# Moving the second gate item's low weights to h's first chunk, spreading the gate splits, and an earlier band bias product

## The chip, the cores and the metric

The kernel runs on one core of a Trainium2 chip. The metric is the device time of one execution in microseconds (us), the median of a few runs. A profiled execution gives the trace from which all rows below are taken; its own time is a little off the median, as the table further down shows.

## The reference

One layer of a streaming encoder on 2048 tokens of width 1024, in float32. Cut to what matters here:

```python
h = rms_norm(x, norm_mix_g)
qa, ka, va, qb, kb, vb, gates = split(h @ w_in)          # gates: 2 * 1024 channels
ya = swa_sink_attention(qa, ka, va, ..., rel_bias)        # 64-token chunks, window 128, 8 query heads
yb = stick_breaking_attention(qb, kb, vb)                 # 8 heads, causal
gate = sigmoid(gates + b_gate)
merged = gate[0] * (ya @ w_proj_a) + gate[1] * (yb @ w_proj_b)
x = x + merged @ w_out
x = x + hierarchical_moe(rms_norm(x, norm_ffn_g), ...)
```

`rel_bias` is a table lookup by distance, the same for every chunk.

## The kernel before

All matrix products run in float32r with the operands split in a high and a low part and three passes (hi*hi, lo*hi, hi*lo), which is the helper at lines 54 to 56. ScalarE (ACT) rounds the high part, VectorE (DVE) subtracts to get the low part.

The program is a row of blocks with a barrier between them. Three matter here.

**Norm and values** (`norm_and_values`) leaves the normalised h, transposed, in SBUF as four chunks of 512 tokens, each with a high and a low half (`h0_hi`, `h0_lo` ... `h3_lo`, 2 MB each).

**Projection and banded attention** (`projection_and_banded_attention`). PE computes 56 units; unit m is weight tile m // 4 (14 tiles of 128 columns) times chunk m % 4, 24 matmuls of 128x512. Units 0 to 23 (FIRST = 24) are stored to `projF`; units 24 to 55 are the heads of the second attention, stored to `qk_hi` and `qk_lo`. ACT's `take(m)` evicts unit m from two PSUM buffers in turn, so PE cannot begin unit m before `take(m-2)`. The other engines have more on their lists beside the units, in program order:

- The 16 tiles of gate weights are split once and kept in DRAM (`wg_d`). SP loads a raw tile (`load_gate`, line 425) into one of two buffers, ACT rounds it (`round_gate`, line 599), DVE subtracts (`split_gate`, line 715), SP stores both halves (`keep_gate`, line 430) and loads the tile after next. Item i has its place behind unit i + 2 on all three queues, so items 0 to 15 stand behind units 2 to 17. The buffers are those of the banded attention (`q`, `s`, `e`, `pT`), so the attention's first load on GpSimd (POOL) and the steps of ACT and DVE that follow wait until every kept gate tile has landed (`gate_kept`).
- The band's bias row is one small matmul (line 841) behind unit 3. DVE waits for it in `tab_steps` (line 648), ahead of everything else on its list; POOL then writes it to DRAM and reads it back skewed.
- From unit 22 on the banded attention runs between half units, in 16 steps n = 0 to 15. Its first step needs POOL's `load(0)` (lines 512 to 515), ACT's `squares(0)` (line 560), POOL's `split_squares(0)` (line 519) and then PE's `sums(0)` (line 783), which stands between the two halves of unit 23. Steps n carry units 26 + 2n and 27 + 2n.
- At the end, when chunks 1 and 2 of h have been used for the last time (units 53 and 54), SP loads what the next block begins with into their place: q, the keys' high and low parts, and the weights of gate item 1. q and keys are each two DMAs of 64 partitions (`load_next`, line 434); a weight half is one DMA of 128 partitions (line 465). All are 512 KB. Gate item 0's weights go to the stage buffer before that (line 461), and PE begins item 0 in step 15 (`gate_pair`).

**Stick-breaking attention and gates** (`stick_breaking_and_gates`). PE goes on with gate item 0's last two groups and the eight groups of item 1 (line 1219 waits for item 1's weights, 24 matmuls), then the first scores (line 1170; also wait for `prep`, DVE's copy of constants at line 1131), and then item 2, whose weights SP asks for at the start of this block (`load_w(2)`, line 988, behind the load of v, line 982). Item 2 also waits for ACT's `take_gate(0)` (line 1077). All of SP's DMAs go out on one queue.

`build` (lines 2606 to 2613) says which chunk holds what: before, q, keys high and keys low are in `h1_hi`, `h1_lo` and `h2_hi`, and the gate weights in `h2_lo`. The trace names them by these chunks.

Of the kernel before, what the change touches and what calls it, by code (L numbers as in the profile page):

```python
# [15 lines left out]
F32 = mybir.dt.float32  # L16
# [287 lines left out]
def projection_and_banded_attention(nc, w_tiles, hT_hi, hT_lo, projF, qk_hi, qk_lo, hT_d, table, onehot, bias_z,  # L304
# [11 lines left out]
    tile_of = lambda m: m // NC_  # L316
    fill_a = lambda n: FIRST + 2 + 2 * n if n < N - 1 else None
    fill_b = lambda n: FIRST + 3 + 2 * n if n < N - 1 else None

    with ExitStack() as c:  # L320
        sb = lambda n, s, d=F32: c.enter_context(nc.sbuf_tensor(n, s, d))
# [73 lines left out]
        @block.sync  # L395
        def _(sp):
            def load_w(t):
                if t >= 3:
                    sp.wait_ge(w_split, t - 2)
                sp.dma_start(w[:, t % 2, :, :], w_tiles[t, :, :, :]).then_inc(w_in[t % 2], 16)  # L400

            def store_unit(m):
                t, cols = tile_of(m), slice(m % NC_ * TC, (m % NC_ + 1) * TC)
                if m < FIRST:
                    sp.wait_ge(out_hi, m + 1)
                    sp.dma_start(projF[t, :, cols], o_hi[:, m % 2, :].bitcast(F32)).then_inc(stored[m % 2], 16)
                else:
                    sp.wait_ge(out_lo, m - FIRST + 1)
                    sp.dma_start(qk_hi[t - NF, :, cols], o_hi[:, m % 2, :].bitcast(F32)).then_inc(stored[m % 2], 16)
                    sp.dma_start(qk_lo[t - NF, :, cols], o_lo[:, m % 2, :].bitcast(F32)).then_inc(stored[m % 2], 16)  # L410

            def store_o(n):
                sp.wait_ge(o_ready, n + 1)
                sp.dma_start(yaT[:, :, n * P:(n + 1) * P].rearrange("t p s -> p t s"),
                             o[:, n % 2, :, :, :].rearrange("p t c s -> p t (c s)")).then_inc(o_stored[n % 2], 16)

            def unit(m):
                if m % NC_ == 2 and tile_of(m) + 2 < NTL:
                    load_w(tile_of(m) + 2)
                store_unit(m)  # L420

            def load_gate(i):
                if i >= 2:
                    sp.wait_ge(gate_split, i - 1)
                sp.dma_start(g_raw[i % 2], gate_tiles[i, :, :, :]).then_inc(gate_in[i % 2], 16)

            def keep_gate(i):
                sp.wait_ge(gate_split, i + 1)
                for b, src in enumerate((g_hi, g_lo)):
                    sp.dma_start(gate_d[b, i, :, :, :], src[i % 2].bitcast(F32)).then_inc(gate_kept[i % 2], 16)  # L430

            def load_next(dst, parts):
                for row, src, tile in parts:
                    sp.dma_start(dst[row:row + HD, 0, :].bitcast(F32), src[tile, 0:HD, :]).then_inc(gate_in[1], 16)

            for u in range(2):
                sp.wait_ge(vhl_stored[u], NT // 2 * 16)
            load_gate(0)
            load_gate(1)
            for h2 in range(2):  # L440
                half = slice(h2 * CHUNK, (h2 + 1) * CHUNK)
                sp.dma_start(sink[half, 0, :], sinks[h2, :].partition_broadcast(CHUNK)).then_inc(const_in, 16)
                sp.dma_start(gq[half, :], g_q).then_inc(const_in, 16)
                sp.dma_start(gk[half, :], g_k).then_inc(const_in, 16)
            sp.dma_start(ident[:, :], ident_d).then_inc(const_in, 16)
            sp.dma_start(pairs, pair_ones).then_inc(const_in, 16)
            for m in range(FIRST + 2):
                unit(m)
                if 2 <= m < NG + 2:
                    keep_gate(m - 2)  # L450
                if 2 <= m < NG:
                    load_gate(m)
            for n in range(N):
                if fill_a(n) is not None:
                    unit(fill_a(n))
                if fill_a(n) == LAST - NC_:
                    sp.wait_ge(w_split, NTL - 1)
                    for u in range(2):
                        sp.wait_ge(gate_kept[u], NG // 2 * 32)
                    for b in range(2):  # L460
                        sp.dma_start(w_first[:, b, :, :].bitcast(F32), gate_d[b, 0, :, :, :]).then_inc(gate_in[0], 16)
                if fill_a(n) == LAST - 2:
                    load_next(next_kl, ((0, qk_lo, 4), (HD, qk_lo, 4)))
                    for b in range(2):
                        sp.dma_start(next_w[:, b, 1, :, :].bitcast(F32), gate_d[b, 1, :, :, :]).then_inc(gate_in[1], 16)
                store_o(n)
                if fill_b(n) is not None:
                    unit(fill_b(n))
                if fill_b(n) == LAST - 3:
                    sp.wait_ge(kept, 2 * (NC_ - 1) * 16)  # L470
                    for u in range(2):
                        sp.wait_ge(stored[u], stored_by(FIRST + 4 * NC_ + 2 + u))
                    load_next(next_q, ((0, qk_hi, 0), (HD, qk_lo, 0)))
                    load_next(next_kh, ((0, qk_hi, 4), (HD, qk_hi, 4)))

        @block.gpsimd
        def _(pool):
# [61 lines left out]
        def _(act):  # L539
# [55 lines left out]
            def round_gate(i):  # L595
                act.wait_ge(gate_in[i % 2], (i // 2 + 1) * 16)
                if i >= 2:
                    act.wait_ge(gate_kept[i % 2], i // 2 * 32)
                nc.scalar.copy(g_hi[i % 2], g_raw[i % 2]).then_inc(gate_rounded, 1)
# [2 lines left out]
            nc.scalar.preload_act_table(ACT.Ln)  # L602
            for m in range(FIRST - 2):
                take(m)
                if 2 <= m < NG + 2:
                    round_gate(m - 2)
            act.wait_ge(const_in, 128)
            act.wait_ge(prep, 3)
            for u in range(2):
# [29 lines left out]
        def _(dve):  # L639
# [78 lines left out]
            tab_steps()  # L718
            for m in range(FIRST):
                take_low(m)  # L720
                if 2 <= m < NG + 2:
                    split_gate(m - 2)
            dve.wait_ge(const_in, 128)
            dve.wait_ge(bias_in, 32)
            for u in range(2):
# [29 lines left out]
        def _(pe):  # L755
# [70 lines left out]

            def gate_pair(kp):
                if kp == 0:
                    pe.wait_ge(gate_in[0], (NG // 2 + 2) * 16)
                    pe.wait_ge(out_hi, LAST - 1)  # L830
                    pe.wait_ge(out_lo, LAST - FIRST - 1)
                for kk in range(2 * kp, 2 * kp + 2):
                    passes3(nc, ps[:, LAST % 2, :], w_first[:, 0, kk, :], w_first[:, 1, kk, :],
                            hT_hi[0][:, kk, :], hT_lo[0][:, kk, :], kk == 0, False)

            for m in range(FIRST - 1):
                unit(m)
                if m == 3:
                    pe.wait_ge(tab_in, 64)
                    pe.wait_ge(tab_split, 3)  # L840
                    nc.tensor.matmul(ps_o[0:8, :, :].rearrange("p c s -> p (c s)")[:, 0:ZP], pair[:, :], oh[:, :],
                                     start=True, stop=True).then_inc(line_mm, 1)
# [31 lines left out]
def stick_breaking_and_gates(nc, qk_hi, qk_lo, vhl, h0_hi, h0_lo, head, gate_w, ps_g, hT_d, w, w_first, w_in, wg_d, b_gate, ident_d, neg_ident, mask_d,  # L874
# [48 lines left out]
    with ExitStack() as c:  # L923
# [239 lines left out]
        def _(pe):  # L1163
            def scores(j):
                h, g, ch, r = UNITS[j]
                u = h % 2
                if j == 0:
                    pe.wait_ge(prep, 1)
                if j == 0:
                    pe.wait_ge(w_in[1], (NG // 2 + 8) * 16)  # L1170
                if j % UH == 0 and h:
                    pe.wait_ge(head_in[u], (h + 1) // 2 * 96)
                unit(pe, scan_done, j - 3)
                width = TC - OFF[j]
                cols = slice(ch * TC + OFF[j], (ch + 1) * TC)
                t = 4 * g + r
                q_t = qs[:, u, P * t:P * (t + 1)]
                nc.tensor.matmul(z[:, j % 3, 0:width], q_t, kh[:, u, cols], start=True, stop=False)
                if ch == g:
                    nc.tensor.matmul(z[:, j % 3, 0:P], nident[:, :], mask[:, :], start=False, stop=False)  # L1180
                nc.tensor.matmul(z[:, j % 3, 0:width], q_t, kl[:, u, cols], start=False, stop=True) \  # L1181
                    .then_inc(z_done, 1)
# [27 lines left out]
            def gate_group(m):  # L1210
# [5 lines left out]
                if k % 2 == 0 and n == 0 and t:  # L1216
                    pe.wait_ge(h_in[g % HSLOTS], loads_of(g % HSLOTS, g) * 32)
                if it == 1 and k == 0:
                    pe.wait_ge(w_in[1], (NG // 2 + 8) * 16)
                if it >= 2 and k == 0:  # L1220
                    pe.wait_ge(w_back[it % 2], it // 2 * 32)
                h_hi, h_lo = h_slot(g)
# [1362 lines left out]
def build(nc, x, x_tiles, g1, w_in, w_vb, w_gate, b_gate, g_q, g_k, sinks, table, wp, wo, g2, g2T, wr, b_all, w_exp,  # L2585
          ident, pair_ones, neg_ident, mask, onehot, cst_d, out):

    with ExitStack() as c:
# [17 lines left out]
        with ExitStack() as c0:  # L2606
# [1 line left out]
            h0_hi, h0_lo = chunk("h0_hi", c0), chunk("h0_lo", c0)  # L2608
            (h1_hi, h1_lo), (h2_hi, h2_lo) = ((chunk(f"h{t}_hi", c0), chunk(f"h{t}_lo", c0)) for t in (1, 2))
            flat = lambda h: h[:, :, :].rearrange("p k c -> p (k c)")  # L2610
            head = [flat(h).rearrange("p (u s) -> p u s", u=2) for h in (h1_hi, h1_lo, h2_hi)]
            gate_w = flat(h2_lo).rearrange("p (b v k c) -> p b v k c", b=2, v=2, k=KD)
            ps_pair = c0.enter_context(nc.psum_tensor("ps_pair", [P, 2, TC], F32))
            with ExitStack() as c1:
                hT_hi, hT_lo = [h0_hi, h1_hi, h2_hi, chunk("h3_hi", c1)], [h0_lo, h1_lo, h2_lo, chunk("h3_lo", c1)]
# [110 lines left out]
```

## Time and profile before

| | us |
|---|---|
| median of 3 runs | 2415.57 (2415.46 to 2418.74) |
| profiled execution, its own time | 2419.01 |
| span of the profiled execution | 2417.1 |
| PE busy | 2349.5 (97% of the span) |
| DVE busy | 1575.3 (65%) |
| ACT busy | 1415.5 (59%) |
| POOL busy | 671.1 (28%) |

Times in the trace count from the start of the span. Norm and values lasts to about 107 us, the projection and banded attention to about 489 us, the stick-breaking block to about 1240 us; the output projection and the experts follow. A row of a timeline shows the start, the duration, the engine, the line, what is written and read, and in brackets how long the engine had been idle and what ended that.

### The profile page before, as it was taken

How to read it: one execution, taken by the hardware profiler on the slowest of the kernel's cores; microseconds unless marked ns; L12 is line 12 of the kernel's file. 1: busy time of each engine (PE TensorE's matmuls, PEld its weight loads, DVE VectorE, ACT ScalarE, POOL GpSimd, SP SyncE). 2: the span in 40 equal slices, each digit the busy share in tenths (PEclk: the TensorE clock that was granted, in tenths of full speed). 3: DMA queues.
4: the chain of work that ended last, by engine and by line, in shares of the span. 5: the costliest groups of instructions: out<-in, count | busy, mean ns of one | idle time of the engine just before them, and what ended most of it. 6: DMA issues, size and time to landing. Idle time of an engine off the chain costs nothing. (4 is left out here: it accounts for less than half of the span.)

```text
span 2417.1 us, 40354 instructions
## 1 busy us (share of the span) xinstructions
PE 2349.5 (97%) x13708; PEld 1932.4 (80%) x13708; DVE 1575.3 (65%) x2303; ACT 1415.5 (59%) x2546; POOL 671.1 (28%) x713
## 2 busy tenths in 40 slices
PE   7999999999999999999989999996999999999997
PEld 6878777778888888888878999985777777777775
DVE  6522555547777777777765334347888788787875
ACT  5323777647676676676753112122677777776775
POOL 0000222134444444444410000000243434333332
PEclk9999999999999999999999999997999999999999
DMA  8687566575655555654356433434899999999995
GB/s 306 204 286 275 196 205 205 141 220 192 197 185 189 183 183 171 200 182 153 116 180 213 131 123 127 132 115 179 314 353 369 353 361 358 355 371 342 369 348 170
DMA packets 204214, 559.03 MB, mean 231 GB/s; under 512 B 21080, under 2 KB 73896, under 8 KB 199216
## 3 DMA queue, kind: packets, MB, share of 16 engines
q1 hardware_dynamic: 179504, 471.01, 55.9%
q0 software_dynamic: 24288, 86.19, 11.8%
q8 instruction: 81, 1.33, 0.2%
q14 instruction: 53, 0.43, 0.1%
q10 hardware_dynamic: 288, 0.07, 0.0%
HBM read 432.87 MB, written 124.32 MB: 231 GB/s over the span
## 5 line engine op out<-in xcount | busy, mean ns | idle before, releaser
L1159 POOL TENSOR_TENSOR sb_sig<-sb_sig,sb_R 128x512 f32<-128x512 f32 (+1 forms) x320 | 332.8, 1040 | 406.2 <-DVE sb_R L1112 406.2
L2368 DVE TENSOR_TENSOR w_region<-ex_w,w_region 128x1024 fp32r<-128x1024 f32 x266 | 304.9, 1217 | 0.0
L1112 DVE TENSOR_TENSOR_SCAN sb_R<-sb_z,sb_R,sb_zeros 128x512 f32<-128x512 f32 x192 | 245.6, 1279 | 62.3 <-ACT sb_z L1055 62.3
L2145 ACT CAST w_region<-ex_w 128x1024 fp32r<-128x1024 f32 x264 | 254.1, 1055 | 0.0
L1067 ACT CAST sb_aT_hi<-sb_pst 128x512 fp32r<-128x512 f32 (+1 forms) x320 | 168.0, 525 | 138.4 <-PE sb_pst L1188 134.4
L1054 ACT ACTIVATE sb_sig<-sb_z 128x512 f32<-128x512 f32 (+1 forms) x320 | 172.2, 538 | 97.6 <-PE sb_z L1181 96.3
L1120 DVE TENSOR_TENSOR sb_aT_lo<-sb_pst,sb_aT_hi 128x512 fp32r<-128x512 f32 (+1 forms) x320 | 192.0, 600 | 54.0 <-ACT sb_aT_hi L1067 52.3
L54 PE MATMUL ex_ps_h<-w_region,ex_x_hi 128*128 128x512 f32 x544 | 219.5, 403 | 2.4 <-DVE ex_x_lo L2363 2.4
L56 PE MATMUL ex_ps_h<-w_region,ex_x_lo 128*128 128x512 f32 x544 | 213.2, 392 | 0.0
L55 PE MATMUL ex_ps_h<-w_region,ex_x_hi 128*128 128x512 f32 x544 | 213.1, 392 | 0.0
L54 PE MATMUL ps_pair<-h_hi,ip_w_hi 128*128 128x512 f32 x448 | 181.2, 405 | 1.9 <-ACT ip_out_hi L549 1.6
L56 PE MATMUL ps_pair<-h_hi,ip_w_lo 128*128 128x512 f32 x448 | 175.1, 391 | 0.0
L55 PE MATMUL ps_pair<-h_lo,ip_w_hi 128*128 128x512 f32 x448 | 175.0, 391 | 0.0
L1055 ACT ACTIVATE sb_z<-sb_z 128x512 f32<-128x512 f32 (+1 forms) x320 | 171.7, 537 | 0.0
L1188 PE MATMUL sb_pst<-sb_ident,sb_sig 128*128 128x128 f32 x1088 | 170.7, 272 | 0.4 <-DVE sb_aT_lo L1120 0.3
L2387 DVE TENSOR_TENSOR w_low<-ex_w,ex_wd_hi 128x1024 fp32r<-128x1024 f32 x136 | 162.9, 1219 | 12.2 <-ACT ex_wd_hi L2164 12.1
L1188 PEld LDWEIGHTS sb_pst<-sb_ident,sb_sig 128*128 128x128 f32 x1088 | 136.8, 140 | 38.7 <-issue 0.7
L54 PE MATMUL mo_ps_m<-w_low,w_region 128*128 128x256 f32 x512 | 148.6, 290 | 9.9 <-DVE w_low L1612 4.5
L54 PE MATMUL ps_pair<-h_hi,h_lo 128*128 128x512 f32 x376 | 150.5, 400 | 4.6 <-DMA h_lo<-wg_d 3.6
L55 PE MATMUL ps_pair<-h_lo 128*128 128x512 f32 x376 | 148.5, 395 | 0.0
L56 PE MATMUL ps_pair<-h_hi,h_lo 128*128 128x512 f32 x376 | 148.3, 395 | 0.0
L56 PE MATMUL mo_ps_m<-w_low,w_region 128*128 128x256 f32 x512 | 146.0, 285 | 0.0
(435 smaller groups left out, 5844.6 us busy)
## 6 DMA issues: line engine op xcount, KB each, us to landing
ex_w<-in_w_exp SPq DMA_DIRECT2D x402, 512.0 KB, 8.0
h_lo<-wg_d SPq DMA_DIRECT2D x126, 512.0 KB, 4.4
gates<-sb_go SPq DMA_DIRECT2D x64, 256.0 KB, 5.0
mo_gates<-gates SPq DMA_DIRECT2D x64, 256.0 KB, 4.1
h_hi<-qk_lo SPq DMA_DIRECT2D x24, 512.0 KB, 7.5
nt_raw<-in_x SPq DMA_DIRECT2D x16, 512.0 KB, 6.1
nt_xT<-in_x_tiles SPq DMA_DIRECT2D x16, 512.0 KB, 4.1
vhl<-nt_vo SPq DMA_DIRECT2D x16, 512.0 KB, 5.3
```

The source lines that it names most:

```text
L54: nc.tensor.matmul(out, w_hi, x_hi, start=first, stop=False)
L55: nc.tensor.matmul(out, w_hi, x_lo, start=False, stop=False)
L56: return nc.tensor.matmul(out, w_lo, x_hi, start=False, stop=last)
L1054: nc.scalar.activation(sig[:, j % 5, 0:width], z[:, j % 3, 0:width], ACT.Sigmoid, scale=HD ** -0.5)
L1055: nc.scalar.activation(z[:, j % 3, 0:width], z[:, j % 3, 0:width], ACT.Sigmoid, scale=-HD ** -0.5) \
L1067: nc.scalar.copy(aT_hi[:, q % 2, b0:4, r * P:(r + 1) * P], ps_t[:, j % 2, b0 * P:TC].rearrange("p (b s) -> p b s", s=P)).then_inc(hi_done, 1)
L1112: nc.vector.tensor_tensor_scan(R[:, r, first + 1:first + width + 1], z[:, j % 3, 0:width], zeros[:, 0:width], start, ALU.mult, ALU.max).th ...
L1120: nc.vector.tensor_tensor(aT_lo[part], ps_t[:, j % 2, b0 * P:TC].rearrange("p (b s) -> p b s", s=P), aT_hi[part], ALU.subtract).then_inc(l ...
L1159: nc.gpsimd.tensor_tensor(sig[:, j % 5, 0:width], sig[:, j % 5, 0:width], R[:, r, first:first + width], ALU.mult).then_inc(a_done, 1)
L1188: last = nc.tensor.transpose(ps_t[:, j % 2, b * P:(b + 1) * P], sig[:, j % 5, b * P - OFF[j]:(b + 1) * P - OFF[j]], ident[:, :])
L2145: nc.scalar.copy(wu_hi[:, j, :], wr[:, j, :]).then_inc(up_rounded, 1)
L2368: nc.vector.tensor_tensor(wu_lo[:, j, :], wr[:, j, :], wu_hi[:, j, :], ALU.subtract).then_inc(up_split, 1)
```

## The change

Three edits, none of which adds or removes an operation.

- The places of the chunks are exchanged: gate weights to `h1_lo`, keys to `h2_hi` and `h2_lo`, q stays in `h1_hi`. With that SP loads the weights of gate item 1 and q after unit 53, and the keys after unit 54 (before: q and keys' high part after unit 53, keys' low part and the weights after unit 54). The semaphores follow: `gate_pair(0)` now waits for gate item 0's weights, item 1's weights and q together, item 1 waits for nothing later, and the first scores wait for the keys alone.
- Gate item i stands behind unit 3 + i + i // 6: units 3 to 8, 10 to 15, 17 to 20, in place of 2 to 17.
- The bias product stands behind unit 1 in place of unit 3.

```diff
+    gate_of = {3 + i + i // 6: i for i in range(NG)}
...
             for m in range(FIRST + 2):
                 unit(m)
-                if 2 <= m < NG + 2:
-                    keep_gate(m - 2)
-                if 2 <= m < NG:
-                    load_gate(m)
+                if m in gate_of:
+                    keep_gate(gate_of[m])
+                    if gate_of[m] + 2 < NG:
+                        load_gate(gate_of[m] + 2)
...
                 if fill_a(n) == LAST - 2:
-                    load_next(next_kl, ((0, qk_lo, 4), (HD, qk_lo, 4)))
-                    for b in range(2):
-                        sp.dma_start(next_w[:, b, 1, :, :].bitcast(F32), gate_d[b, 1, :, :, :]).then_inc(gate_in[1], 16)
+                    load_next(next_kh, ((0, qk_hi, 4), (HD, qk_hi, 4)), gate_in[1])
+                    load_next(next_kl, ((0, qk_lo, 4), (HD, qk_lo, 4)), gate_in[1])
...
                 if fill_b(n) == LAST - 3:
...
-                    load_next(next_q, ((0, qk_hi, 0), (HD, qk_lo, 0)))
-                    load_next(next_kh, ((0, qk_hi, 4), (HD, qk_hi, 4)))
+                    for b in range(2):
+                        sp.dma_start(next_w[:, b, 1, :, :].bitcast(F32), gate_d[b, 1, :, :, :]).then_inc(gate_in[0], 16)
+                    load_next(next_q, ((0, qk_hi, 0), (HD, qk_lo, 0)), gate_in[0])
...
-                if 2 <= m < NG + 2:
-                    round_gate(m - 2)
+                if m in gate_of:
+                    round_gate(gate_of[m])
...
-                if 2 <= m < NG + 2:
-                    split_gate(m - 2)
+                if m in gate_of:
+                    split_gate(gate_of[m])
...
                 if kp == 0:
-                    pe.wait_ge(gate_in[0], (NG // 2 + 2) * 16)
+                    pe.wait_ge(gate_in[0], (NG // 2 + 6) * 16)
...
-                if m == 3:
+                if m == 1:
...
                 if j == 0:
-                    pe.wait_ge(w_in[1], (NG // 2 + 8) * 16)
+                    pe.wait_ge(w_in[1], (NG // 2 + 4) * 16)
...
                 if it == 1 and k == 0:
-                    pe.wait_ge(w_in[1], (NG // 2 + 8) * 16)
+                    pe.wait_ge(w_in[0], (NG // 2 + 6) * 16)
...
-            head = [flat(h).rearrange("p (u s) -> p u s", u=2) for h in (h1_hi, h1_lo, h2_hi)]
-            gate_w = flat(h2_lo).rearrange("p (b v k c) -> p b v k c", b=2, v=2, k=KD)
+            head = [flat(h).rearrange("p (u s) -> p u s", u=2) for h in (h1_hi, h2_hi, h2_lo)]
+            gate_w = flat(h1_lo).rearrange("p (b v k c) -> p b v k c", b=2, v=2, k=KD)
```

## Rows read from the trace of the kernel before

**Rows 1.** Waits of PE over the span: total us, times, longest us.

```profile
PE ps_pair L54 <- DMA h_lo<-wg_d: 3.6, 1, 3.6
PE ps_pair L54 <- ACT ip_out_hi L549: 1.6, 2, 1.3
```

**Rows 2.** Timeline of ACT, 133 to 231 us: start, duration, line, operation, [idle before].

```profile
133.23 0.59 ACT L549 COPY ip_out_hi<-ps_pair 128x512 f32<-128x512 f32 x1 [4.32 <-PE ps_pair L56]
143.68 1.05 ACT L599 CAST ba_e<-ba_s 128x1024 fp32r<-128x1024 f32 x1 [9.86 <-DMA ba_s<-in_w_gate]
...
222.32 0.59 ACT L549 COPY ip_out_hi<-ps_pair 128x512 f32<-128x512 f32 x1 [4.85 <-PE ps_pair L56]
...
230.86 0.63 ACT L560 ACTIVATE ba_sq<-ba_q 128x512 f32<-128x512 f32 x1 [1.57 <-DVE ba_sink L729]
```

**Rows 3.** Timeline of DVE, 127 to 145 us.

```profile
127.56 0.34 DVE L648 COPY ba_sq<-ba_ps_o 8x192 f32<-8x192 f32 x1 [13.34 <-PE ba_ps_o L841]
...
144.76 1.23 DVE L715 TENSOR_TENSOR ba_q<-ba_s,ba_e 128x1024 fp32r<-128x1024 f32 x1 [14.46 <-ACT ba_e L599]
```

**Rows 4.** Timeline of SP, the second store of a kept gate tile.

```profile
146.37 0.43 SPq L430 DMA_DIRECT2D wg_d<-ba_q  x1
```

**Rows 5.** Timeline of POOL, 225 to 234 us: the band's first load and split.

```profile
225.48 0.79 POOL L512 DMA_DIRECT2D ba_q<-projF  x1 [85.42 <-DMA projF<-ip_out_hi]
...
226.81 0.56 POOL L515 DMA_DIRECT2D ba_v<-projF  x1
...
232.61 1.70 POOL L519 TENSOR_TENSOR ba_sq_lo<-ba_sq,ba_sq_hi 128x704 fp32r<-128x704 f32 x1 [3.43 <-ACT ba_sq_hi L562]
```

**Rows 6.** DMA issues, issue to landing in us: last kept store, median of eight, first v load.

```profile
wg_d<-ba_qnvn SPq DMA_DIRECT2D x1, 512.0 KB, 3.9
wg_d<-ba_qnvn SPq DMA_DIRECT2D x8, 512.0 KB, 5.9
ba_v<-projF POOLq DMA_DIRECT2D x1, 96.0 KB, 3.7
```

**Rows 7.** Timeline of PE: first sums of the band, and the border of the blocks.

```profile
235.72 0.39 PE L783 MATMUL ba_ps_q<-ba_sq_hi,ba_ones 128*128 128x512 f32 x1
...
483.30 0.47 PE L54 MATMUL ps_pair<-h_hi,w_stage_r 128*128 128x512 f32 x1
...
494.92 0.80 PE L54 MATMUL ps_pair<-h_hi,h_lo 128*128 128x512 f32 x1 [3.63 <-DMA h_lo<-wg_d]
...
503.23 0.39 PE L1178 MATMUL sb_z<-h_lo,h_hi 128*128 128x512 f32 x1
...
505.75 0.50 PE L54 MATMUL ps_pair<-h_hi,h_lo 128*128 128x512 f32 x1 [0.94 <-ACT sb_go L1077]
```

**Rows 8.** Windows: length, busy of five engines, PEclk, DMA share, GB/s.

```profile
144.00:146.00 2.00, 0.72 (x4) 0.59 (x4) 1.23 (x1) 2.00 (x3) 0.00 (x0) 1.00 0.99 334
478.00:480.00 2.00, 2.00 (x13) 1.05 (x11) 0.17 (x1) 2.00 (x12) 0.00 (x0) 1.00 0.92 201
494.00:496.00 2.00, 1.08 (x3) 0.89 (x4) 0.00 (x0) 0.00 (x0) 0.00 (x0) 0.50 1.09 382
1244.00:1246.00 2.00, 0.86 (x4) 0.86 (x5) 2.00 (x4) 1.31 (x3) 0.00 (x0) 0.72 0.85 262
472.00:504.00 32.00, 28.07 (x124) 20.71 (x124) 7.73 (x21) 7.79 (x24) 2.65 (x5) 0.89 0.99 273
```

**Rows 9.** Timeline of SP at the border: first load of q, loads of item 2.

```profile
472.47 0.47 SPq L434 DMA_DIRECT2D h_hi<-qk_hi  x1
...
492.40 0.97 SPq L988 DMA_DIRECT2D h_lo<-wg_d  x2
```

**Rows 10.** DMA issues at the border: second load of q, second load of item 2.

```profile
h_hi<-qk_lo SPq DMA_DIRECT2D x1, 512.0 KB, 7.6
h_lo<-wg_d SPq DMA_DIRECT2D x1, 512.0 KB, 11.6
```

**Rows 11.** Timeline of DVE at the border: the copy that sets prep.

```profile
497.13 0.22 DVE L1131 CAST sb_mask<-sb_sig 128x128 bf16<-128x128 f32 x1
```

More of the change, by code:

```diff
@@ L430, in keep_gate, with load_next @@
                     sp.dma_start(gate_d[b, i, :, :, :], src[i % 2].bitcast(F32)).then_inc(gate_kept[i % 2], 16)
-            def load_next(dst, parts):
+            def load_next(dst, parts, done):
                 for row, src, tile in parts:
-                    sp.dma_start(dst[row:row + HD, 0, :].bitcast(F32), src[tile, 0:HD, :]).then_inc(gate_in[1], 16)
+                    sp.dma_start(dst[row:row + HD, 0, :].bitcast(F32), src[tile, 0:HD, :]).then_inc(done, 16)
             for u in range(2):
```

## The prediction

> **What bounds the kernel now.** PE is busy for 97% of the span, so time is to be had only where PE waits or runs at a lower clock. I read PE's waits first: the change can touch two of them, one of 3.6 us for gate item 1's weights and two short ones, 1.6 us together, for the eviction of a unit [rows 1]. Then the timelines around each, to see who is late and who would be late next.
>
> The first pair comes from DVE. It stands at the bias product until 127.56 (idle 13.34) [rows 3], so the first gate splits are late, the next raw tile is loaded while POOL writes the bias, and ACT sits idle for 9.86 us in front of it with an eviction queued behind [rows 2]. Evictions of units 4 and 20 start at 133.23 and 222.32, 89.09 us apart; undisturbed they are 4.85 + 0.59 = 5.44 us apart [rows 2], 87.04 us for sixteen. PE loses **2.05 us** here.
>
> At the border PE waits 3.63 us until 494.92 and then runs 24 matmuls in 503.23 - 494.92 = 8.31 us [rows 7], where a unit of 24 takes 5.44. The granted clock behind the wait is 0.50, the lower level of 1.2 GHz [rows 8]. So the wait costs 3.6 + 2.9 = **6.5 us**.
>
> **The change part by part.**
>
> *Bias product and gate places.* No instruction is added. With the bias product behind unit 1, DVE is free some 11 us earlier, and item 0 is due behind unit 3. The first stall goes: -2.05. The product itself costs PE the same at its new place. The bias traffic moves ahead of the gate loads; the stores of units 0 and 1 that it now meets are needed only two units later.
>
> What is late next is the end of the list. Item 15 moves from unit 17 to unit 20, and POOL's first load of the band waits until it has landed in DRAM. In before that load was released by the store of unit 20, at 225.48, not by a gate [rows 5]. Step by step in after: eviction of unit 20 at 222.32 - 2.05 = 220.27, done 220.86. Rounding to split is 144.76 - 143.68 = 1.08 [rows 2, 3]; split to the second store's issue is 146.37 - 144.76 = 1.61 [rows 3, 4]; so the second store is issued at 223.55. The last kept store of before, the one with the least traffic beside it, landed after 3.9 us [rows 6]: 227.45. POOL then issues q, k, v; v goes out 226.81 - 225.48 = 1.33 later [rows 5] and lands after 3.7 [rows 6]: 232.5. From the start of the squares to the end of POOL's split is 232.61 + 1.70 - 230.86 = 3.45 [rows 2, 5]: 235.95. PE would reach the first sums at 235.72 - 2.05 = 233.67 [rows 7] and now waits **2.3 us**. Queued behind are the second half of unit 23 and all of the band. Net of this part: +0.3. Bounds: -2.05 if that wait does not arise; +2.3 if the store takes 5.9, the median of its eight [rows 6]. I take +0.3, with the 3.9: like that store, item 15's is the last one, with no gate tile loaded behind it.
>
> *The border.* The weights of item 1 and q now go out behind unit 53, from 472.47. The second load of q landed 7.6 us after an issue at about 472.98, so at 480.6 [rows 9, 10]; with 1 MB of weights ahead, at 382 GB/s 2.7 us [rows 8], it lands at 483.3. The start of item 0, which now waits for it, was at 483.30 [rows 7]: just in time, and a stall of a microsecond there is hidden by what follows. Item 1 then runs right behind item 0 at the upper clock, and the first scores could start 3.6 + 2.9 = 6.5 us earlier, at 496.7. They still wait for DVE's constants, done at 497.13 + 0.22 = 497.35 [rows 11]: 497.4, and three of them take about 1.6, to 499.0. The keys are now last in the queue where the weights were, and land where those did, before 494.92: no wait.
>
> Next is item 2, and here the gain ends. Its start needs ACT's eviction, 505.75 - 503.23 = 2.5 us behind the first scores [rows 7], so 499.9 in after; and its own weights. SP issued those from 492.40, two in 0.97 us, the second at about 492.9, and it landed 11.6 us later: **504.5** [rows 9, 10]. That is not late issue but a backlog: from 472 to 504 the DMA engines are 0.99 busy at 273 GB/s [rows 8], because q and keys, 3 MB, move at about 201 GB/s (478 to 480) where the weights move at 382 [rows 8]. The change puts the same loads in another order in front of item 2's weights. So these land at 504.5 again, PE starts item 2 at 504.6, and the gain is 505.75 - 504.6 = **1.15**, not 5.8.
>
> The Trainium skill, SBUF — State Buffer, section "Door 1: The DMA port swizzle", says that a transfer to partitions 0 to 63 or 64 to 127 reaches half of the 16 ports, and under "Can I just issue two DMAs to hit both halves?" that two such transfers serialise. It gives about 218 GB/s; this trace shows 201. It speaks against this change: by it no reordering of these loads shortens the queue.
>
> PE is then idle from 499.0 to 504.6, 5.6 us. In before the clock stayed at 1.00 behind a wait of 1.3 us (144 to 146) and was down behind 3.63 (494 to 496, 0.50) and behind a wait that ended at 1245 (0.72) [rows 1, 7, 8]. So I expect item 2 to start at the lower clock and to lose what item 1 lost in before, 2.9 us. Border: -1.15 + 2.9 = +1.7. Bounds: -1.15 (clock stays) and +1.7.
>
> The skill's page TensorE: Matmul & The Clock Gate, section "HAM oscillation — how this bites in real kernels", tells of the same: PE waits for a DMA and its next burst starts at half clock. The rows at 494 agree.
>
> **Sum.** +0.3 + 1.7 = +2.0 us. Behind the border PE stays the bound through the stick-breaking block, and I let the shift pass through. The profiled execution would go from 2419.01 to 2421.0; it stands 3.4 above the median, so the median goes from 2415.57 to **2417.6**. A run of this kernel can tell about 0.2% (4.8 us) from no change.
>
> **The rivals.**
> 1. *One of the two new costs is not paid*: the band's first load isn't delayed (-2.05), or the clock does not fall at item 2 (-1.15). For it: rows bracket both only from afar. One alone gives -0.35 or -0.85, both -3.2: 2412.4 to 2415.2. Chance 0.22.
> 2. *The backlog gives way*: item 2's weights land by 500, because the queue is not strictly kept or weights and half-width loads overlap. Then the gain at item 2 is 5.8, with no idle and no fall of the clock: -5.8 + 0.3 = -5.5 (2410.1), or -7.8 (2407.8) if the start's gain stays too. For it speaks only that the share of 0.99 need not mean that nothing can overlap; against it the 201 and 273 GB/s. Chance 0.11.
> 3. *Slower: item 15's store drags the clock down at the first sums.* The wait there is 2.3 by the sum, between 1.3 (clock kept) and 3.63 (fell). It reaches 3.6 when the store takes 5.2 us; at 5.9 the part costs +2.3 and 2.9 more for the clock, with the border +6.9: 2422.5. Against it: no gate tile is loaded beside that store any more. Chance 0.09.
>
> **How the numbers follow.** Forecast, both costs paid in part or whole, +0.5 to +4.0 (2416.1 to 2419.6): 0.58. The range reaches down to the near edge of rival 2 (2410.0) and up past the forecast's upper end of 2419.6 to 2420.0, and leaves out most of rivals 2 and 3, some 0.16. Faster by over 0.2% is rival 2: 0.11. Slower by over 0.2% is rival 3: 0.09. The rest, 0.80, is within.
>
> **What would show each step.** In the changed kernel's trace: no wait of PE for the eviction before unit 20; a wait of 1 to 4 us at the first sums, released by POOL's split, with POOL's first load released by the store of a gate tile. No wait at item 1, the first scores near 497.5 released by DVE's constants, then a wait of about 5 us for item 2's weights, and a granted clock of 0.50 behind it. The prediction is wrong if item 2's weights land much before 504, or if PE's wait at the first sums is missing.

## The result, and the profile after

The changed kernel is slower: 2419.95 us against 2415.94 us for the kernel before, medians of 19 runs each on the same chip, a ratio of 1.0018 with a 95% interval of 1.0012 to 1.0025, some 4 us. One of the runs of the kernel before took 4768.37 us, which its median does not feel. The forecast was +2.0. Two costs were forecast, +0.3 in the first units and +1.7 at the border of the blocks; the first came out at +3.4, the second at +0.1.

Three marks cut the profiled execution of any of these kernels: ACT's eviction of unit 0, its cast of unit 24 (the first behind the band's first sums), and PE's first full-width scores behind gate item 2. The first fence is of the kernel before, the second of the changed one; in both, timelines of ACT and PE.

```profile
111.06 0.59 ACT L549 COPY ip_out_hi<-ps_pair 128x512 f32<-128x512 f32 x1 [1.40 <-PE ps_pair L56]
244.82 0.58 ACT L549 CAST ip_out_hi<-ps_pair 128x512 fp32r<-128x512 f32 x1 [2.81 <-PE ps_pair L56]
511.98 0.48 PE L1178 MATMUL sb_z<-h_lo,h_hi 128*128 128x512 f32 x1
```

```profile
111.43 0.59 ACT L550 COPY ip_out_hi<-ps_pair 128x512 f32<-128x512 f32 x1 [1.40 <-PE ps_pair L56]
248.59 0.58 ACT L550 CAST ip_out_hi<-ps_pair 128x512 fp32r<-128x512 f32 x1 [4.05 <-PE ps_pair L56]
515.87 0.48 PE L1179 MATMUL sb_z<-h_hi 128*128 128x512 f32 x1
```

First to second mark, "start" from here on: 133.76 before, 137.16 after, **+3.40**. Second to third, "border": 267.16 and 267.28, **+0.12**. Behind the third mark the rest takes 1905.1 and 1904.9. So the time comes from the start.

PE's largest waits between the first and the third mark in the changed kernel, in total, times, longest (for before: [rows 1]):

```profile
PE ba_ps_q L784 <- POOL ba_sq_lo L520: 3.9, 2, 3.6
PE ps_pair L54 <- DMA h_lo<-wg_d: 3.5, 1, 3.5
PE sb_z L1179 <- DVE sb_R L1134: 1.6, 1, 1.6
PE ps_pair L54 <- DMA h_hi<-qk_lo: 0.7, 1, 0.7
```

The waits for an eviction are gone, and so is the one for item 1's weights; the 3.5 us stand at item 2 now. New and largest is the first sums' wait for POOL. Its chain, from the timelines of DVE, SP, POOL, ACT and PE (for before: [rows 2 to 5, 7]):

```profile
117.05 0.35 DVE L649 COPY ba_sq<-ba_ps_o 8x192 f32<-8x192 f32 x1 [2.55 <-PE ba_ps_o L842]
...
224.08 0.43 SPq L431 DMA_DIRECT2D wg_d<-ba_qnvn  x1
...
228.19 0.79 POOL L513 DMA_DIRECT2D ba_q<-projF  x1 [97.49 <-DMA wg_d<-ba_qnvn]
...
229.52 0.56 POOL L516 DMA_DIRECT2D ba_v<-projF  x1
...
234.34 0.63 ACT L561 ACTIVATE ba_sq<-ba_q 128x512 f32<-128x512 f32 x1 [6.72 <-DMA ba_v<-projF]
...
236.07 1.67 POOL L520 TENSOR_TENSOR ba_sq_lo<-ba_sq,ba_sq_hi 128x704 fp32r<-128x704 f32 x1 [4.19 <-ACT ba_sq_hi L563]
...
237.79 0.50 PE L784 MATMUL ba_ps_q<-ba_sq_hi,ba_ones 128*128 128x512 f32 x1 [3.59 <-POOL ba_sq_lo L520]
```

The band's first load is now released by the store of a gate tile (before: of a unit, at 225.48 [rows 5]), and everything to PE follows from it. Behind the wait and at the border the clock is at its lower level, 1.2 GHz, for a while. Windows: length, busy of five engines, PEclk, DMA share, GB/s:

```profile
238.00:240.00 2.00, 2.00 (x7) 1.67 (x7) 0.00 (x0) 0.90 (x2) 0.00 (x0) 0.55 0.01 3
240.00:242.00 2.00, 2.00 (x6) 1.54 (x6) 0.00 (x0) 1.97 (x4) 0.00 (x0) 0.60 0.00 0
508.00:510.00 2.00, 1.74 (x4) 1.48 (x5) 0.51 (x1) 0.00 (x0) 1.46 (x2) 0.50 0.73 287
510.00:512.00 2.00, 2.00 (x7) 1.56 (x7) 0.00 (x0) 0.00 (x0) 0.00 (x0) 0.69 0.18 66
```

The border itself, timelines of PE, SP and DVE (for before: [rows 7, 9, 11]):

```profile
487.95 0.50 PE L54 MATMUL ps_pair<-h_hi,w_stage_r 128*128 128x512 f32 x1 [0.65 <-DMA h_hi<-qk_lo]
...
494.68 0.98 SPq L989 DMA_DIRECT2D h_lo<-wg_d  x2
...
502.61 0.23 DVE L1131 CAST sb_nident<-sb_sig 128x128 bf16<-128x128 f32 x1 [9.41 <-DMA sb_ident<-in_ident]
502.75 0.22 DVE L1132 CAST sb_mask<-sb_sig 128x128 bf16<-128x128 f32 x1
...
503.02 0.51 PE L1179 MATMUL sb_z<-h_hi 128*128 128x512 f32 x1 [1.60 <-DVE sb_R L1134]
...
508.26 0.77 PE L54 MATMUL ps_pair<-h_hi,h_lo 128*128 128x512 f32 x1 [3.54 <-DMA h_lo<-wg_d]
```

### The profile page after: what moved, and what is told of

It reads as the page before. It is cut to its first block and busy times, and to the rows that moved or that the text cites. A ratio compares the mean times of both kernels' runs of the same rounds, so it can differ in the third digit from the quotient of the medians.

```text
span 2420.8 us, 40354 instructions
## 1 busy us (share of the span) xinstructions
PE 2350.0 (97%) x13708; PEld 1932.9 (80%) x13708; DVE 1576.0 (65%) x2303; ACT 1416.6 (59%) x2546; POOL 668.2 (28%) x713
```

## The experiments

My theory after this reading: the loss is the last gate item, which stands behind unit 20 and delays the band's first load; the border only moves a wait from item 1 to item 2. Rivals: the earlier bias product costs the time, or the border does. The table gives both stretches against the kernel before's profile, and the time against the kernel before's median on the same chip. The sums are those of one profiled execution each, and most lie 0.2 to 1.8 us below the differences of the medians (c_after 0.3 above). The rest behind the third mark, left out of them, takes 1902.3 to 1905.8 us in these profiles (e6 aside), in no order that goes with the edits; the profiled executions of before and of the change stand 3.1 and 2.7 us above their medians.

| kernel | last gate item behind unit | start | border | sum | median | ratio, 95% |
|---|---|---|---|---|---|---|
| the change | 20 | +3.40 | +0.12 | +3.5 | +4.0 | 1.0018 (1.0012 to 1.0025) |
| c_after, the same again | 20 | +4.33 | +0.03 | +4.4 | +4.1 | 1.0017 (1.0008 to 1.0026) |
| e1 | 18 | -2.04 | -0.56 | -2.6 | -1.0 | 0.9997 (0.9988 to 1.0006) |
| e11 | 19 | -2.05 | +0.29 | -1.8 | -0.7 | 0.9996 (0.9987 to 1.0005) |
| e2, border as before | 20 | +1.36 | -0.27 | +1.1 | +2.6 | 1.0007 (0.9998 to 1.0016) |
| e3, border alone | 17 | -0.46 | -0.14 | -0.6 | +0.1 | 1.0004 (0.9995 to 1.0013) |
| e4 | 20 | +2.73 | -0.47 | +2.3 | +3.1 | 1.0011 (1.0002 to 1.002) |
| e5 | 20 | +2.72 | -2.43 | +0.3 | +0.5 | 1.0002 (0.9993 to 1.0011) |
| e6, other data | 20 | +2.57 | -3.22 | -0.7 | | |
| e7 | 18 | -2.05 | -3.80 | -5.9 | -4.7 | 0.9982 (0.9973 to 0.9991) |
| e8, bias product alone | 17 | -2.04 | -0.38 | -2.4 | -1.8 | 0.9991 (0.9982 to 1.0) |
| e9 | 18 | -2.05 | -3.93 | -6.0 | -4.2 | 0.9981 (0.9972 to 0.999) |
| e10, gates to 18 alone | 18 | -2.04 | -1.13 | -3.2 | -2.1 | 0.9992 (0.9983 to 1.0001) |

**Gate items without the skipped units (e1).**

```diff
-    gate_of = {3 + i + i // 6: i for i in range(NG)}
+    gate_of = {3 + i: i for i in range(NG)}
```

> The changed kernel with the gate items behind units 3 to 18 in a row, without the two skipped units; bias product and border stay as changed. Theory (the last gate item, behind unit 20, delays the band's first load): the load is again released by the store of a unit, PE's 3.6 us wait at the first sums is gone and the granted clock stays at 1.00 there; the start keeps its gain of 2.05 us, the border its +0.1: 1.9 us below the kernel before, about 2414.0. Rival (the earlier bias product and its traffic cost the time): PE still loses 3 to 4 us between 110 and 245 us and the time stays near 2420. Rival (the border costs the time): no wait at the first sums, but the time stays at 2417 or more.

Timelines of POOL and PE in e1:

```profile
223.64 0.79 POOL L513 DMA_DIRECT2D ba_q<-projF  x1 [93.08 <-DMA projF<-ip_out_hi]
...
233.89 0.39 PE L784 MATMUL ba_ps_q<-ba_sq_hi,ba_ones 128*128 128x512 f32 x1
```

The load is released by a unit's store again, PE does not wait at the first sums, and the start is 2.04 us shorter than before's. That confirms the place of the loss: bias product and border are those of the change. The median, -1.0 us, is less than the expected -1.9, within its interval; that interval lies wholly below the change's.

**One skipped unit (e11).**

```diff
-    gate_of = {3 + i + i // 6: i for i in range(NG)}
+    gate_of = {3 + i + i // 9: i for i in range(NG)}
```

> The changed kernel with one unit skipped in place of two: gate items behind units 3 to 11 and 13 to 19. Theory (one more unit, 5.4 us, between the last gate item and the first sums is more than the 3.0 to 3.8 us that PE waits there): the last gate tile lands about 222.5, ahead of the store that releases the band's first load, there is no wait at the first sums, and the start is 2.05 us shorter than before's: the time of the kernel with units 3 to 18, some 5 to 6 us below the changed kernel. Rival (the spread over more units costs by itself): a wait of 1 us or more at the first sums, or a time between the two.

Timeline of POOL in e11:

```profile
224.47 0.79 POOL L513 DMA_DIRECT2D ba_q<-projF  x1 [94.42 <-DMA projF<-ip_out_hi]
```

The load is released by a unit's store, and the start is again 2.05 us shorter. Units 18 and 19 cost nothing, unit 20 costs 3.4 to 6.4 us of the start (six profiles against -2.05): over these three places a step, not a slope, because of one release that decides. The time against e1 is not told apart (-0.7 and -1.0), the start is.

**The border as before (e2), the border alone (e3).** e2 takes the chunks and loads of the border from the kernel before, e3 gates and bias product:

```diff
-            head = [... for h in (h1_hi, h2_hi, h2_lo)]
+            head = [... for h in (h1_hi, h1_lo, h2_hi)]
...
-    gate_of = {3 + i + i // 6: i for i in range(NG)}
+    gate_of = {2 + i: i for i in range(NG)}
...
-                if m == 1:
+                if m == 3:
```

> The changed kernel with the border as before (q, keys and weights in their old chunks and order); bias product and gate places stay as changed. Theory: the whole loss is at the first sums, so PE still waits about 3.6 us there, at the clock's lower level behind it, and the time is 3.4 us above the kernel before, 2419.3. Rival (the border costs the time): 2.05 us below the kernel before, 2413.9.

> The kernel before with the border alone changed: gate places and bias product as before. Theory: the wait moves from item 1 to item 2 and is as long, so the time is that of the kernel before within 1.5 us, 2414.8 to 2417.5; PE's wait for item 1's weights is gone, and one of 3 to 5 us for item 2's stands there, with the second load of those landing 30 to 32 us behind the first load of the row. Rival (the border costs the time): 3.5 to 4.5 us above before. Rival (the exchange gains what it removes): 5 us or more below before.

e3 is as expected: the wait stands at item 2, and the time does not move. Timeline of PE in e3:

```profile
503.94 0.76 PE L54 MATMUL ps_pair<-h_hi,h_lo 128*128 128x512 f32 x1 [3.73 <-DMA h_lo<-wg_d]
```

How far single profiles scatter shows where nothing was changed: e3's start is -0.46, e10's border -1.13. Over the profiles the border takes 266.60 to 267.45 us in the six kernels with the change's border (the change, c_after, e1, e3, e4, e11) and 266.03 to 267.16 in the four with the old one (before, e2, e8, e10), so the exchange of the chunks gains nothing.

e2 loses less than expected, +1.1 by the marks. PE waits 3.15 us at the first sums there, but its clock stays up behind it. Timeline and window of e2:

```profile
237.16 0.50 PE L784 MATMUL ba_ps_q<-ba_sq_hi,ba_ones 128*128 128x512 f32 x1 [3.15 <-POOL ba_sq_lo L520]
```

```profile
238.00:240.00 2.00, 2.00 (x10) 1.65 (x10) 0.00 (x0) 1.85 (x3) 0.00 (x0) 1.00 0.00 0
```

That the border costs the time falls with e3; in e2 the sign and the wait speak for the theory, the size does not, and its interval includes 1. Its median, +2.6, is nearer the expected +3.4: the profiled execution, 2417.57 us, is 1.2 below it. Whether the clock fell in the other executions is not shown.

**Weight tile 7 behind the band's loads (e4).**

```diff
-                if m % NC_ == 2 and tile_of(m) + 2 < NTL:
+                if m % NC_ == 2 and tile_of(m) + 2 < NTL and m != FIRST - 2:
                     load_w(tile_of(m) + 2)
                 store_unit(m)
+                if m == FIRST - 2:
+                    load_w(tile_of(m) + 2)
```

> The changed kernel with one load moved: weight tile 7 (512 KB) goes out behind the store of unit 22 and no longer ahead of the band's first loads. Theory (v's load landed after 4.7 us and not 3.7 because this load was ahead of it): v lands after 3.5 to 4.0 us and PE's wait at the first sums is 2.4 to 2.9 us, with a load released by a gate tile's store as in the changed kernel. If the clock falls behind such a wait too, the time is 1.0 us below the changed kernel's; if it does not, 2.7 us below. Rival (the landing is set by something else): v still after 4.7 us, the wait still 3.6 us, the time that of the changed kernel.

Landing of the first v load in e4, then in the changed kernel (DMA issues: KB, us to landing):

```profile
ba_v<-projF POOLq DMA_DIRECT2D x1, 96.0 KB, 4.1
```

```profile
ba_v<-projF POOLq DMA_DIRECT2D x1, 96.0 KB, 4.7
```

The four other kernels with the last item behind unit 20 have 5.0, 4.2, 3.9 and 3.9. So 4.1 without the tile ahead, just outside the expected 3.5 to 4.0, lies among those with it: not shown that the tile sets the landing, and my theory on this point stays open. What the profiles do show: in these six, where a gate tile's store releases the load, v lands after 3.9 to 5.0 us, in the eight where a unit's store does, after 3.1 to 3.8. PE's wait is 3.02 in e4, above the expected 2.4 to 2.9, and the clock falls behind it all the same.

**The changed kernel again (c_after).**

> The changed kernel itself once more, beside these on the same chip. Theory: its wait at the first sums (3.0 to 3.6 us) and the one at item 2 (3.2 to 3.6 us) lie where the clock falls in some executions and for a shorter or longer stretch in others; so its times scatter over some 5 us or more, from 2417 on, while a kernel without the first of the two scatters less. Rival (a fixed cost elsewhere): scatter as in the kernel with units 3 to 18, 3.5 us.

The wait is 3.79 here, above the expected 3.0 to 3.6, and the clock falls for longer (0.50 from 236 to 242), so the start costs 4.3. The times, 2418.0 to 2422.7, scatter over 4.7 us, e1's over 3.6; but e11, which has no wait there, scatters over 5.5. That the clock's fall makes the scatter is not shown.

**Bias product alone (e8), gate places alone (e10).** Both start from the kernel before; e8 moves only the bias product to unit 1, e10 only the gate items to units 3 to 18.

> The kernel before with the bias product behind unit 1 and nothing else changed: gate items behind units 2 to 17, border as before. Theory (the stall in the first units comes from the late bias product alone): PE no longer waits for an eviction there, no new wait at the first sums (the band's first load is released by the store of a unit), 2.05 us below the kernel before. Rival (item 0 behind unit 2 is itself too early): the stall or part of it stays, 0 to 1.3 us below.

> The kernel before with the gate items behind units 3 to 18 and nothing else changed: bias product behind unit 3, border as before. Theory: DVE still stands at the bias product until 127.6, later than item 0 is due, so the stall stays in part: 0 to 1.3 us below the kernel before. Rival (the places of the gates alone remove it): 2.05 us below. No wait at the first sums by either.

Each one alone takes the whole 2.05 us (start -2.04 in both), so for e10 the rival was right. DVE's copy of the bias line stands at 117.22 in e8 and at 127.82 in e10; in e10 the evictions still run late, that of unit 8 by 1.8 us (at 157.03, where 138.94 + 3 x 5.44 = 155.26 was due), but the second PSUM buffer covers it and no wait of PE is left. The change did the same thing twice, and only the skipped units had a price.

**Item 2's weights ahead of v (e5), and with gates to 18 (e7).**

```diff
+            load_w(2)
             load_v(0)
-            load_w(2)
```

> The changed kernel with one exchange: in the stick-breaking block gate item 2's weights (1 MB) are asked for ahead of v of the first head. Theory (item 2's weights come at the end of a backlog that the queue works off in order): they land about 2.5 us earlier, since v no longer stands ahead of them; PE's wait for them shrinks from 3.5 to about 1 us, the clock stays at its upper level behind it, and the border gains 2.5 to 3.9 us; PE's first use of v is some 15 us later and stays free of a wait. The time is 2.5 to 3.9 us below the changed kernel's. Rival (they land by their own length or by a fixed delay and not by what is ahead): the same wait of 3 to 3.6 us and the time of the changed kernel.

> The changed kernel with the gate items behind units 3 to 18 and gate item 2's weights ahead of v. Theory: both gains add up, the start keeps its 2.05 us (no wait at the first sums) and the border loses its last wait, so about 2.5 us below the kernel with units 3 to 18 alone and 3 to 5 us below the kernel before: 2411 to 2413. Rival (a faster border only moves the wait to ACT or to the scan behind it): the time of the kernel with units 3 to 18 alone.

PE at the start of item 2, timelines of e5, then of e7:

```profile
504.77 0.77 PE L54 MATMUL ps_pair<-h_hi,h_lo 128*128 128x512 f32 x1 [1.21 <-DMA h_lo<-wg_d]
```

```profile
500.30 0.50 PE L54 MATMUL ps_pair<-h_hi,h_lo 128*128 128x512 f32 x1 [0.94 <-ACT sb_go L1078]
```

In e5 the wait shrinks to 1.2 us as expected; the border gains 2.55 us on the change's (-2.43 against +0.12), the lower end, because the clock falls all the same. In e7 ACT is the releaser, the clock stays, and the border is 3.8 us shorter than before's. e7 is faster than both kernels: 2412.61 us against 2417.28 us for before and 2421.36 us for the change (c_after) on that chip.

**q and keys over 128 partitions (e6).** It loads other data into the same places, so only its border is compared; the whole takes 2457.13 us, 39.9 more than before.

```diff
-                for row, src, tile in parts:
-                    sp.dma_start(dst[row:row + HD, 0, :].bitcast(F32), src[tile, 0:HD, :]).then_inc(done, 16)
+                src, tile = parts[0][1:]
+                for cols in (slice(0, S // 2), slice(S // 2, S)):
+                    sp.dma_start(dst[:, 0, cols].bitcast(F32), src[tile, :, cols]).then_inc(done, 16)
```

> The changed kernel with q and the keys at the border loaded as two DMAs of 128 partitions and half the columns each, in place of two of 64 partitions and all columns: as many DMAs, as many bytes, in the same places. What it loads is other data (the high or the low part of two heads in place of both parts of one), so the first head's result is another. Theory (the backlog comes of the 64-partition loads' 201 GB/s): q and the keys move at 350 GB/s or more, the queue is some 6 us shorter, item 2's weights land by about 502 where they landed at 508, PE's wait for them and the fall of the clock behind it are gone, and the first scores come earlier too, since DVE's constants land sooner. The time is 4 to 8 us below the changed kernel's. Rival (the backlog is one of bytes): the weights land near 508 and the time is that of the changed kernel.

The expectation for the whole time was a mistake: with another result of the first head the experts get other tokens, and run 576 products of a kind where c_after runs 544, 12.8 us more in this one of three passes (groups of PE by line, e6 then c_after: busy, mean ns, idle):

```profile
L54 PE MATMUL ex_ps_h<-w_region,ex_x_hi 128*128 128x512 f32 x576 | 232.3, 403 | 2.4 <-DVE ex_x_lo L2365 2.4
```

```profile
L54 PE MATMUL ex_ps_h<-w_region,ex_x_hi 128*128 128x512 f32 x544 | 219.5, 404 | 2.4 <-DVE ex_x_lo L2364 2.4
```

At the border, item 2 no longer waits for its weights: ACT releases it at 503.66. The clock is at its lower level behind it all the same (0.50 from 504 to 506), against what was expected. Windows of e6, then of the changed kernel, from the first of these loads to the landing of item 2's weights:

```profile
475.00:503.00 28.00, 25.70 (x127) 18.99 (x125) 7.42 (x20) 8.86 (x27) 2.65 (x5) 1.00 1.03 330
...
484.00:486.00 2.00, 2.00 (x13) 1.65 (x12) 1.02 (x1) 0.26 (x1) 0.00 (x0) 1.00 1.12 121
```

```profile
476.00:508.00 32.00, 26.14 (x127) 19.15 (x126) 9.75 (x24) 11.37 (x32) 3.90 (x6) 1.00 1.03 299
```

The queue is 4 us shorter, 28 for 32, not the 6 expected. So the 64-partition loads are a part of the backlog; another part remains at 121 GB/s with a share of 1.12, in a stretch that holds yaT's store, a unit's stores and full-width loads of the keys, but no half-width load; which of these is slow was not separated. Door 1 of the Trainium skill's page SBUF — State Buffer (section "Door 1: The DMA port swizzle") points the right way here, with less than the prediction drew from it.

**q on the keys' semaphore (e9).** On top of e7, item 0 waits for weights alone.

```diff
-                    load_next(next_q, ((0, qk_hi, 0), (HD, qk_lo, 0)), gate_in[0])
+                    load_next(next_q, ((0, qk_hi, 0), (HD, qk_lo, 0)), gate_in[1])
...
-                    pe.wait_ge(gate_in[0], (NG // 2 + 6) * 16)
+                    pe.wait_ge(gate_in[0], (NG // 2 + 4) * 16)
...
```

> The kernel with gate items behind units 3 to 18 and gate item 2's weights ahead of v, and one thing more: q counts on the keys' semaphore, so gate item 0 waits for weights alone and the first scores wait for q too. Theory: PE's 0.9 us wait for q ahead of item 0 goes and nothing takes its place, since q lands long before the first scores: 0.9 us below that kernel, about 5 us below the kernel before. Rival (the first scores wait for DVE's constants and those for the end of the block before, with the DMA backlog as it is): the 0.9 us come back as a longer wait for the constants, the time stays.

PE at the start of item 2, timeline of e9:

```profile
498.70 0.76 PE L54 MATMUL ps_pair<-h_hi,h_lo 128*128 128x512 f32 x1 [1.52 <-ACT sb_go L1078]
```

The wait ahead of item 0 is gone, and the first scores start 2.2 us earlier than in e7. But item 2 then waits 1.52 us for ACT and starts at the lower clock (matmul of 0.76 us where e7's took 0.50). It starts 1.55 us earlier behind the second mark than in e7 and takes 1.42 us longer to the third, so the border gains 0.1 us of the 0.9; neither the theory nor the rival had this. Against before it is as e7: 0.9981.

## Why the prediction was wrong, point by point

- **The stall of the first units (-2.05): right.** The six kernels that have one edit or both and no late release (e1, e7, e8, e9, e10, e11) have a start 2.04 or 2.05 us shorter. That two edits each remove it was not foreseen.
- **The wait at the first sums (2.3): place, releaser and chain right, size too small.** It measured 3.59, and 2.76 to 3.79 in six profiles. From the second store's issue to POOL's load 4.1 us passed (228.19 - 224.08), where the store's landing of 3.9 stood in the sum; v's landing took 4.7 (3.9 to 5.0 in the six), where the sum had 3.7 from a load that a unit's store releases. That one term is 1.0 of the 1.3 us. The bound of +2.3 for this part held for the wait, not for what it drags along.
- **The clock at the first sums (not priced): this is the step that failed.** The sum let the clock stay behind 2.3 us, because it stayed behind 1.3 and fell behind 3.63; the fall stood only in rival 3, from 3.6 us on. It fell behind waits of 2.76 and 3.02 and stayed behind 3.15. Start + 2.05 - wait gives its price: 1.9 in the change, then 2.6 (c_after), 1.8 (e4), 1.9 (e5), 1.9 (e6), and 0.3 in e2. In the change, then, 1.3 us of the miss are the longer wait and 1.9 the clock. So a fall of the clock at the first sums, as in rival 3, is what happened, at a price of about 1.9, not 2.9; the wait came to 3.59 by v's landing and not by a store of 5.2 us, as that rival had it.
- **The backlog at the border: right.** Item 2's start lies 508.26 - 248.59 = 259.67 behind the second mark, before 505.75 - 244.82 = 260.93: a gain of 1.26, forecast 1.15. Its cause was only in part the half-width loads (e6).
- **The clock at item 2 (2.9): mis-sized.** From item 2's start to the third mark it takes 7.61, before 6.23: 1.4. The idle time was 3.5 us, not 5.6, since the first scores came late themselves: DVE's constants were done at 502.75 + 0.22 = 502.97, not at 497.35 + 3.77 = 501.12 (3.77 is the shift of the second mark), since they too wait for a load, `sb_ident`, which the sum left at its date of before. The shorter idle time does not explain the 1.4: item 1 in before lost 2.9 behind a wait as long, 3.63. There the clock stayed low for longer, 0.50 from 494 to 500 ([rows 8] and the windows of before below), in the change 0.50 from 508 to 510 and 0.69 in the next 2 us. What sets that length stays open. So the border is +0.1, not +1.7.

```profile
496.00:498.00 2.00, 2.00 (x6) 1.59 (x5) 0.39 (x6) 0.00 (x0) 0.00 (x0) 0.50 1.15 295
498.00:500.00 2.00, 2.00 (x6) 1.54 (x5) 0.00 (x0) 0.00 (x0) 0.00 (x0) 0.50 1.03 412
500.00:502.00 2.00, 2.00 (x8) 1.59 (x8) 0.00 (x0) 0.00 (x0) 0.00 (x0) 0.80 0.90 369
```

- **Sum.** +0.3 became +3.4, +1.7 became +0.1. The two misses of the clock have opposite signs and partly cancel; the total, +4.0 for +2.0, looks better than its steps.

## What to carry over

When work is moved towards the end of a phase, look for the one release that the next phase waits on and compare dates: up to it the move is free (units 18 and 19), behind it PE waits (unit 20). Where the path is PE's, price a new wait of some 3 us with a fall of the clock behind it, here another 1.8 to 2.6 us in five of six profiles. If a transfer at the end of a full queue decides, ask first what stands ahead of it that is needed later: exchanging two lines, v and item 2's weights, was worth more than re-placing four chunks.

## What the runs showed of the hardware

- The length of the last wait does not tell whether the granted clock falls. At the first sums it fell behind 2.76 (e6), 2.92 (e5) and 3.02 (e4) and stayed behind 3.15 (e2). At the border it fell behind two short waits close together (e5: 1.2 and 1.2 us, then 0.60; e6: 1.7 and 0.9, then 0.50; e9: 0.5 and 1.5, then 0.56) and stayed at 1.00 behind 1.4 and 0.9 (e7). The Trainium skill's page TensorE: Matmul & The Clock Gate, section "HAM oscillation — how this bites in real kernels", tells of waits for DMAs; in e6 and e9 the last releaser was ACT. What decides in these cases stays open.
- One fall of the clock cost 1.4 to 1.9 us at most places here, 2.6 at the first sums of c_after and 2.7 to 2.9 at item 1 in the kernel before, e2 and e8.
- One stretch of 2 us had the DMA engines fully busy at 121 GB/s (e6), the weights' stretch 382 [rows 8]: the share alone does not tell how much a queue can still take.
